# Expert weights loaded in parts during the output projection, and a column-split sum, in a streaming encoder step

### What does this kernel compute?

```python
def layer_tail(x, o_sb, o_dsa, g_sb, g_dsa, ...):
    merged = g_sb * (o_sb @ w_sb_branch) + g_dsa * (o_dsa @ w_dsa_branch)
    h = x + merged @ w_out                       # (544, 1024) @ (1024, 1024)
    return h + hier_moe(rms_norm(h, norm2_g), ...)

def hier_moe(h, w_group, w_router, w_gate, w_up, w_down):
    # top-1 group of 4, then top-2 of the 8 experts in it -> weights comb (row, 32)
    for each expert e:                           # float32
        hh = silu(x @ w_gate[e]) * (x @ w_up[e]) * comb[:, e]   # 1024 -> 256
        y += hh @ w_down[e]                                     # 256 -> 1024
```

### What does the change do?

Slot 4's gate and up are placed over `merged` in another layout, one quarter per prompt tile, and each quarter is loaded when that tile's output projection is done. Slot 6's halves of gate and up are each loaded when a tile's rows of `X` have been used, and its down weights likewise before the last tile. Expert 7 (slot 0 again) is loaded in two halves, the first on a new semaphore raised half way through gate/up of expert 0. The sample's sum is two matmuls of 256 columns into partitions 0 to 63 and 64 to 127 of one bank, rather than one of 512 columns; its rows of `h` are read and stored in two pieces to match. The sum of expert 29 moves behind the last down projection.

```diff
+        gu_by_tiles = merged[:, :, N_META:N_META + SEQ].rearrange("p k (f g c) -> p g k f c", f=2, g=2)
...
-        ys_sum = bank[2][0:2 * DEC, :]
+        ys_sum = [bank[2][2 * DEC * j:2 * DEC * (j + 1), 0:256] for j in range(2)]
...
+            def load_half(slot, e, g, half, arrived):
+                sp.dma_start(moe_gu[slot][:, 2048 * g + 1024 * half:2048 * g + 1024 * (half + 1)],
+                             (wg, wu)[g][bass.ds(e * P, P), 1024 * half:1024 * (half + 1)]).then_inc(arrived, 16)
+
+            def rows_used(i):
+                sp.wait_ge(h_out, 16 * (i + 1))
+                sp.wait_ge(tr_ready, T_X2 + 2 * (i + 1))
+                sp.wait_ge(ss2_ready, 2 * (i + 1))
+                sp.wait_ge(x2_ready, 2 * (i + 1))
+
             for i, t in enumerate(ORDER):
+                if i:
+                    rows_used(i - 1)
+                if i == 1:
+                    load_down(6, TURN[6], 0, dn_in[6])
+                elif i > 1:
+                    load_half(6, TURN[6], ORDER[i - 1] // 2, ORDER[i - 1] % 2, gu_in[6])
                 if i == NT - 1:
+                    sp.wait_ge(x2_stored[ORDER[1]], 16)
+                    sp.wait_ge(x2_stored[ORDER[3]], 16)
+                    load_down(6, TURN[6], 1, dn_in[6])
                     sp.wait_ge(pj_ready, pj_used[12])
                     load_gate_up(5, TURN[5], gu_in[5])
-                    sp.wait_ge(pj_ready, pj_used[13])
-                    load_gate_or_up(4, TURN[4], 0, gu_in[4])
-
                     sp.wait_ge(x2_ready, 2 * NT)
                     sp.dma_start(xn2_d[TOFF[t]:TOFF[t] + TOK[t], :], x2row[0:TOK[t], i % 2, :]).then_inc(x2_stored[t], 16)
                 sp.wait_ge(h_ready, i + 1)
                 dst = out["y_prompt"][P * t:P * (t + 1), :] if t < NT - 1 else hs_d
                 sp.dma_start(dst, X[0:TOK[t], t, :]).then_inc(h_out, 16)
-            load_gate_or_up(4, TURN[4], 1, gu_in[4])
-            for n in range(4, MS - 1):
-                for j in range(2):
-                    load_down(n, TURN[n], j, dn_in[n])
-
-            n = MS - 1
-            sp.wait_ge(tr_ready, T_X2 + 2 * NT)
-            sp.wait_ge(h_out, 16 * NT)
-            for i in (1, 3):
-                sp.wait_ge(x2_stored[ORDER[i]], 16)
+                if i:
+                    sp.wait_ge(pj_ready, J_WO[i] + 2)
+                    f, g = t // 2, t % 2
+                    w = (wg, wu)[g][bass.ds(TURN[4] * P, P), :].rearrange("p (k f c) -> p k f c", k=KT, f=2)
+                    sp.dma_start(gu_by_tiles[:, g, :, f, :], w[:, :, f, :]).then_inc(gu_in[4], 16)
+            for j in range(2):
+                load_down(4, TURN[4], j, dn_in[4])
+
             sp.wait_ge(gathers_sent, 1)
             for j in range(2):
-                load_down(n, TURN[n], j, dn_in[n])
-            sp.wait_ge(gath[0], 16)
-            load_gate_up(n, TURN[n], gu_in[n])
+                load_down(5, TURN[5], j, dn_in[5])
+            rows_used(NT - 1)
+            load_half(6, TURN[6], 1, 1, gu_in[6])
 
             for n in range(MS, NE + 1):
-                if n < NE:
+                if n == MS:
+                    sp.wait_ge(gu_half, 1)
+                    for g in range(2):
+                        load_half(0, TURN[n], g, 0, gu_in[0])
+                    sp.wait_ge(gu_ready, 1)
+                    for g in range(2):
+                        load_half(0, TURN[n], g, 1, gu_in[0])
+                elif n < NE:
                     sp.wait_ge(gu_ready, n - MS + 1)
...
             def add_sample(q, first, last, done):
-                nc.tensor.matmul(ys_sum, of_sample[:, q, :], Yb[:, q, :], start=first, stop=last,
-                                 skip_group_check=True).then_inc(done, 1)
+                for j in range(2):
+                    ins = nc.tensor.matmul(ys_sum[j], of_sample[:, q, :], Yb[:, q, 256 * j:256 * (j + 1)], start=first,
+                                           stop=last, skip_group_check=True)
+                ins.then_inc(done, 1)
...
-                pe.wait_ge(gu_in[n % MS], 32 * (n // MS + 1))
-                gate_up(n % 2, n % MS, gu_ready, gu_late if n == NE - 1 else None)
+                pe.wait_ge(gu_in[n % MS], 32 * (n // MS + 1) + (32 if n % MS in (4, 6) or n >= MS and n % MS == 0 else 0))
+                gate_up(n % 2, n % MS, gu_ready, gu_late if n == NE - 1 else None, n == 4, gu_half if n == 0 else None)
...
-                if n >= 2:
+                if 2 <= n < NE - 1:
                     add_sample_in_turn(n - 2)
...
-            for n in range(NE - 2, NE):
+            for n in range(NE - 3, NE):
                 add_sample_in_turn(n)
```

More of the change, by code:

```diff
@@ L389, in build @@
         of_sample = side[:, 640 + 2 * NBLK:640 + 2 * NBLK + 2 * 2 * DEC].rearrange("p (i s) -> p i s", i=2)
-        ys_rows = side[0:2 * DEC, 128:640]
+        ys_rows = side[:, 128:384]
         val_at = [v.rearrange("p (c v e) -> p c v e", c=2, v=3)
@@ L543, in build @@
         gu_late = sem("gu_late")
+        gu_half = sem("gu_half")
         of_sample_ready = sem("of_sample_ready")
@@ L767, in _ @@
+            for j in range(2):
+                load_down(4, TURN[4], j, dn_in[4])
             sp.wait_ge(gathers_sent, 1)
             for j in range(2):
-                load_down(n, TURN[n], j, dn_in[n])
-            sp.wait_ge(gath[0], 16)
-            load_gate_up(n, TURN[n], gu_in[n])
+                load_down(5, TURN[5], j, dn_in[5])
+            rows_used(NT - 1)
+            load_half(6, TURN[6], 1, 1, gu_in[6])
             for n in range(MS, NE + 1):
-                if n < NE:
-                    sp.wait_ge(gu_ready, n - MS + 1)
[L776 to L783, removed]
+                if n == MS:
[6 more added lines that the diff above has]
+                elif n < NE:
+                    sp.wait_ge(gu_ready, n - MS + 1)
+                    if n < NE - 1:
+                        load_gate_up(n % MS, TURN[n], gu_in[n % MS])
+                    else:
+                        for half, arrived in enumerate((gu_in[n % MS], gu_late)):
+                            for g in range(2):
+                                load_half(n % MS, TURN[n], g, half, arrived)
@@ L784, in _ @@
                 if n == MS + 2:
-                    sp.dma_start(ys_rows, hs_half).then_inc(hs_in, 16)
+                    for j in range(2):
+                        sp.dma_start(ys_rows[2 * DEC * j:2 * DEC * (j + 1), :], hs_half[:, 256 * j:256 * (j + 1)])\
+                            .then_inc(hs_in, 16)
                 if n > MS:
@@ L802, in _ @@
             sp.wait_ge(ys_ready, 1)
-            sp.dma_start(ys_half, ys_rows).then_inc(ys_out, 16)
+            for j in range(2):
+                sp.dma_start(ys_half[:, 256 * j:256 * (j + 1)], ys_rows[2 * DEC * j:2 * DEC * (j + 1), :]).then_inc(ys_out, 16)
             for q in range(2):
                 sp.wait_ge(y_out[q], NE // 2 * 16)
-            sp.wait_ge(ys_out, 16)
+            sp.wait_ge(ys_out, 32)
             sp.wait_ge(keys_out, 16 * 6 * (NT + 1))
@@ L1400, in x_to_width, with gate_up @@
                 last.then_inc(done, 1)
-            def gate_up(q, slot, done, late=None):
-                wv = moe_gu[slot].rearrange("p (g k c) -> p g k c", g=2, k=KT)
+            def gate_up(q, slot, done, late=None, by_tiles=False, half=None):
+                wv = gu_by_tiles if by_tiles else moe_gu[slot].rearrange("p (g k f c) -> p g k f c", g=2, k=KT, f=2)
                 for k in range(KT):
@@ L1409, in gate_up @@
                             bank[4 * q + 1][64 * f:64 * f + 64, 0:256].rearrange("p (g c) -> p g c", g=2),
-                            xgT[:, q, k % 4, k // 4, :], wv[:, :, k, P * f:P * (f + 1)], start=k == 0, stop=k == KT - 1)
+                            xgT[:, q, k % 4, k // 4, :], wv[:, :, k, f, :], start=k == 0, stop=k == KT - 1)
+                    if half is not None and k == KT // 2 - 1:
+                        last.then_inc(half, 1)
                 last.then_inc(done, 1)
@@ L2441, in _ @@
                 dve.wait_ge(o_step, MAX_OVER * 12)
-            dve.wait_ge(hs_in, 16)
+            dve.wait_ge(hs_in, 32)
             dve.wait_ge(ys_added, NE)
-            nc.vector.tensor_tensor(ys_rows, ys_rows, ys_sum, ALU.add).then_inc(ys_ready, 1)
+            nc.vector.tensor_tensor(ys_rows, ys_rows, bank[2][:, 0:256], ALU.add).then_inc(ys_ready, 1)
 _SHAPES = {
```

### Where does the old version spend its time?

One profiled execution on the slowest core, in us unless ns is written; L12 is line 12 of the kernel. 1 busy time (PEld: TensorE's weight loads), 2 busy tenths in 40 slices (PEclk: granted clock), 3 DMA queues, 4 the chain that ended last, 5 costly groups with the idle time before them and its releaser, 6 DMA issues.

```text
span 884.2 us, 11608 instructions
## 1 busy us (share of the span) xinstructions
PE 836.9 (95%) x4477; PEld 498.5 (56%) x4477; DVE 319.7 (36%) x917; ACT 233.6 (26%) x482; POOL 184.1 (21%) x225
## 2 busy tenths in 40 slices
PE   5999999999999999899999999999499999999996
PEld 2465344488665665576676676455355555555552
DVE  4322564999544442122232346445621111111111
ACT  3021233012233333234333360212112222222221
POOL 2214440000232332200000001100123333333332
PEclk9999999999999999999999999999689999999999
DMA  8621220213300200110304069613889999999994
GB/s 266 180 96 67 62 96 1 84 64 131 112 1 1 96 1 1 57 46 1 143 1 96 1 219 411 269 47 142 331 342 387 393 401 401 399 402 395 403 395 105
DMA packets 54935, 155.76 MB, mean 176 GB/s; under 512 B 15256, under 2 KB 17528, under 8 KB 46944
## 3 DMA queue, kind: packets, MB, share of 16 engines
q1 hardware_dynamic: 46304, 141.73, 42.4%
q0 software_dynamic: 8576, 13.28, 5.6%
HBM read 147.10 MB, written 15.99 MB: 184 GB/s over the span
## 4 chain that ended last, share of the span: by engine, by line
PE 86%; DVE 3%; POOL 3%; DMA 3%; ACT 2%; issue 2%; SPq 0%; POOLq 0%; DVEq 0%; ACTq 0%
PE quad L831 18%; PE pair L1162 9%; PE quad L1408 7%; PE pair L1408 7%; PE quad L1297 6%; PE pair L1025 5%; PE quad L899 3%; PE pair L1419 3%; PE quad L1419 3%; PE quad L1434 3%; PE pair L821 2%; PE quad L1119 2%; POOL arena L1881 2%; PE pair L946 1%; PE quad L1399 1%
## 5 line engine op out<-in xcount | busy, mean ns | idle before, releaser
L831 PE MATMUL quad<-ring_w,xnT 128*128 128x512 f32 (+1 forms) x192 | 79.3, 553 | 0.0
L1025 PE MATMUL pair<-xnT,ring_w 128*128 128x272 f32 x256 | 68.9, 404 | 0.9 <-POOLq L1887 0.9
L1162 PE MATMUL pair<-xnT,ring_w 128*128 128x272 f32 x256 | 65.8, 403 | 0.0
L1945 POOL DMA_INDIRECT out_y_prompt<-ring_w,idx x32 | 50.8, 1586 | 62.7 <-ACT ring_w L1758 60.8
L831 PE MATMUL quad<-xnT,ring_w 128*128 128x280 f32 (+1 forms) x256 | 60.6, 396 | 0.0
L1940 POOL DMA_INDIRECT ring_w<-xn_d,idx x32 | 33.2, 1038 | 106.7 <-PE quad L1399 51.0
L2187 DVE CUSTOM_DVE_ANT_0 arena<-quad,arena 128x528 f32<-128x528 f32 (+4 forms) x34 | 17.7, 521 | 103.9 <-PE quad L1217 60.9
L1162 PEld LDWEIGHTS pair<-xnT,ring_w 128*128 128x128 f32 x256 | 46.5, 189 | 15.3 <-issue 6.9
L1025 PEld LDWEIGHTS pair<-xnT,ring_w 128*128 128x128 f32 x256 | 45.7, 190 | 16.4 <-issue 7.9
L831 PEld LDWEIGHTS quad<-xnT,ring_w 128*128 128x128 f32 x256 | 48.2, 190 | 11.3 <-issue 0.8
L831 PEld LDWEIGHTS quad<-ring_w,xnT 128*128 128x128 f32 x192 | 34.3, 189 | 31.7 <-issue 26.1
(11 more groups left out here) (284 smaller groups left out, 1256.7 us busy)
## 6 DMA issues: line engine op xcount, KB each, us to landing
arena<-in_w_gate SPq DMA_DIRECT2D x23, 1024.0 KB
arena<-in_w_up SPq DMA_DIRECT2D x23, 1024.0 KB
arena<-in_w_down SPq DMA_DIRECT2D x40, 512.0 KB
ring_w<-in_w_in SPq DMA_DIRECT2D x8, 2048.0 KB, 8.6
ring_w<-in_w_down SPq DMA_DIRECT2D x20, 512.0 KB
xnT<-in_w_gate SPq DMA_DIRECT2D x4, 1024.0 KB
xnT<-in_w_up SPq DMA_DIRECT2D x4, 1024.0 KB
hreg<-in_w_gate SPq DMA_DIRECT2D x4, 1024.0 KB
```

Of the source, the lines that this page charges most:

```text
L831: last = nc.tensor.matmul(o, l, r, start=i == 0, stop=i == len(mms) - 1)
L1025: last = nc.tensor.matmul(bank[6 + job % 2][:, 0:hi - lo], chunk8(6 + cb // 4)[:, k, c0:c0 + P], xT[:, k, lo:hi], start=k == 0, stop=k == ...
L1162: last = nc.tensor.matmul(bank[6 + job % 2][:, 0:hi - lo], w[:, k, c0:c0 + P], rhs[:, k, lo:hi], start=k == 0, stop=k == kt - 1)
L1945: pool.indirect_dma_start(yp_half, bass.IndirectOffsetOnAxis(ap=rows, axis=0), Yb[:, q, :], None, bounds_check=2 * SEQ - 1, oob_is_err=Fal ...
```

### How long did it take before?

| | us |
|---|---|
| median of 3 runs | 883.45 (883.32 to 885.83) |
| profiled execution | 886.04 |
| its span | 884.2 |
| TensorE busy | 836.9 (95%) |
| VectorE / ScalarE / GpSimd busy | 319.7 / 233.6 / 184.1 |

### Did it help?

The kernel needs nearly the same time, 0.33% less.

| | before | after |
|---|---|---|
| median of 10 runs, us | 883.48 (880.86 to 886.35) | 880.47 (878.72 to 882.86) |
| ratio | | 0.9967, 95% interval 0.9951 to 0.9983 |
| profiled execution, us | 886.04 | 879.46 |
| its span, us | 884.2 | 877.7 |
| TensorE busy, us | 836.9 (95%) | 822.8 (94%) |

The kernel became 3.0 us faster, where 14 were forecast. The spans of the two profiled executions lie 6.5 us apart, since that of before was one of its slowest and that of after one of its quickest; the medians decide. In the experiments differences are worked out from the ratios, which can differ by up to 1 us from the difference of the two medians.

A forecast was written before the change was run, and what follows sets the result against it. The prediction took DMA's weight stream as the bound: TensorE would gain 18 us, but last weights near 856.5 us, the last down projection at 857.5 and the same tail give 869.5 us, 8 times in 10 between 865 and 875.

The forecast's parts named there:

- The sum in two column groups saves time on TensorE: Expert stage: splitting the sample's 1.02 us sum saves some 0.48 us per expert, period 6.78 us, 14.4 us over 30 periods.
- The stream caps the gain, and TensorE will wait for weights in the last experts: Expert stage: DMA caps TensorE's 18 us gain to some 14 to 15 us, with weight waits in the last few experts.
- Where the cap lies: End of expert stage: last down weights land near 856.5 us, last down projection starts at 857.5, tail ends near 869.
- The pace of the stream: Weight queue: 8.60 us per expert, from gate-weight issues at 731.36 and, twelve experts later, 834.61 us.
- The start: First refills: possible near 639 us; 1 MB then, 1 MB at 642.5, full pace from 647.3 us.
- The third: End of the weight stream: 24.3 experts' worth at 8.60 us from 647.3 puts the last down weights near 856.5 us.
- What 4 MB moved into the output projection are worth against the cap: Output projection: about 4 MB of loads move into its idle DMA stretch; the cap counts from the first refill, near 639 us.
- The first gather comes 3 to 4 us sooner: Before the expert stage: TensorE waits 5.19 us for the first gather; moving about 4 MB earlier gives 3 to 4 us back.
- The feared loss: SyncE queue: new loads and waits delay store and gathers 8 us, weight waits lower the clock: 887 us; slower: 0.02.
- The baseline: Whole kernel: starts from the 884.2 us span, last down projection at 872.47 and 11.7 us of tail.

### Why the prediction missed

The main cause: the change makes TensorE quicker than the weight stream, and the stream ends only some 4 us earlier than before (its last weights land at 865.4 us; in the kernel before 49 GB/s still flowed from 868 to 870). The kernel before had its last weights about 3 us ahead of the last down projection, which started at 872.47; about that lead is what the change could take. Of the 13 us that the change is worth when the stream is light, 10 are lost, and the profile after has 8.9 us of gate/up waiting for weights that no wait of the profile before has. With half of the down weights of experts 7 to 31 left out, the changed kernel's ratio to the kernel before fell from 0.9967 to 0.9855; the same cut left the kernel before at 1.0002.

The forecast had this cap, but put it 9 us too early. In what follows a refill is a load into a slot whose expert has been worked off; the first one is expert 7's.

- **The sum in two column groups saves time on TensorE: right, slightly over-sized.** The forecast was 0.48 us per expert and a period of 6.78 us; the trace has 0.42 and 6.84. The sum took 1.02 us before and 0.60 after. The Trainium skill (TensorEngine Tiling (Array Packing), Theoretical Speedup) gives up to a factor of two for a small dimension of 64. By it 1.02 us would become 0.51 at best, an estimate; the measured 0.60 lies near that.
- **The stream caps the gain, and TensorE will wait for weights in the last experts: right.** The waits begin at expert 25, counted from 0, and from there the experts come 8.53 us apart.
- **Where the cap lies: wrong, and this is the step that failed.** The forecast had the last weights in at 856.5 us. In the trace they are in at 865.4 (the last load is issued at 850.3 and takes 15.2 us), and the last down projection starts at 865.50, not 857.5. Three terms were mis-sized.

The pace of the stream was put at 8.60 us per expert, read between two issues of the queue in the kernel before. The queue of the weights moved these bytes from 660 to 840 us, before and after (packets, MB, share):

```profile
q1 hardware_dynamic: 11908, 64.66, 87.4%
q1 hardware_dynamic: 11908, 64.57, 87.0%
```

That is 359 GB/s, or 8.76 us for the 3.15 MB of an expert, in both kernels: the pace was too short for the kernel before as well, and over the 23 experts that were left at 660 us it makes 4 us. The issues probably misled because the queue was still filling where the interval began: it took the gate load before that one in 0.33 us, while the last one of the interval needed 4.32:

```profile
724.10 0.33 SPq L723 DMA_DIRECT2D arena<-in_w_gate  x1
```

The start was the second term. The first refill was put at 639 us and came at 640.87, and the stream was taken as full from 647.3 on, but from 648 to 660 us all queues together moved 339 GB/s, against 398 with the split sum alone. The refills had moved 5.65 MB by 660 us, where the forecast's sum has 6.9; 1.2 MB at 359 GB/s is over 3 us. Why the stream was slow in those 12 us, with its engines busy at a share of 0.99, stays open. The third is the end: 25 experts are 78.6 MB, 73.0 were left at 660 us, and at 359 GB/s they take 203 us, to 863. The last 2 us come from the run-down of the queue, which the forecast put at nothing: all queues together moved 288 GB/s between 860 and 864 us, and 23 between 864 and 868.
- **What 4 MB moved into the output projection are worth against the cap: nothing, as the forecast's sum had it.** It counted only from the first refill on. The stream moved more in the output projection and ran dry in return: 26 GB/s between 636 and 642 us, where the kernel before moved 314. With the split sum alone the stream was full there, and both kernels had moved 21.6 MB from 560 to 660 us. On that kernel, 2 MB of expert 6's gate and up weights left out, ahead of the first refill, changed nothing (0.9968 against 0.9969), and 2.1 MB of the down weights of experts 16 to 19 left out, behind it, gave 5.4 us (0.9908).
- **The first gather comes 3 to 4 us sooner: over-sized.** TensorE's wait for it went from 5.19 to 3.92 us, and gate/up of expert 0 starts 2.35 us earlier. With the split sum alone, and so with the loads of before, the wait was 4.42 us, so part of this is scatter between executions. With the new loads and the old sum the kernel took 1.1 us less (0.9988, 0.9977 to 0.9999).
- **The feared loss did not come.** The forecast's way to a slower kernel was that the new waits hold up the gathers by 8 us and that waits for weights lower TensorE's clock. The gather came sooner, and the granted clock was 1.00 from 660 to 864 us in the changed kernel, with waits of up to 1.96 us.
- **The baseline.** The sum started from the span of one execution that took 886.04 us, 2.6 above the median of 883.48, and gave its end within the span as the kernel's time, which is some 1.8 us more. The two slips nearly cancel, by luck.

The split sum alone took the kernel to 0.9969 of before, all of the change to 0.9967. Whether the new loads add up to 1 or 2 us on top of the sum is not settled: the trace of the changed kernel ends 1.4 us before that of the sum alone (877.7 against 879.1), the medians do not separate them.

### What carries over to other kernels?

When a queue feeds an engine from a ring of slots, find the first refill, the one that has to wait for a slot, and divide the bytes that come after it by the measured rate of that queue: that gives the earliest end. Here only fewer bytes behind that point moved it; an earlier refill, or a higher rate, would by the same sum. Filling the first set of slots sooner helps only as far as it brings that refill forward. Here the stream, at its full rate beside an engine that was always busy, was ahead by about 3 us at the end; cutting the engine's work was worth about that lead, and then the engine waited. Take the stream's pace from landings or from the bytes that its queue moves in a saturated stretch. The distance between two issues is too short while the queue is still filling: 8.60 us per expert in the kernel before, where the bytes say 8.76.

### What did the runs show of the hardware?

- One core's DMA held 397 or 398 GB/s from 660 to 840 us in every kernel here that had all of its refills. In the kernels before and after some 359 of it were weights, and 37 and 38 gathers and scatters. The Trainium skill (DMA: Bandwidth & Descriptors, Measured (HBM→SBUF, 128 partitions, SWDGE, issued from GpSimd)) has 425 GB/s for 16 MB with the pair's other core idle. The 398 measured here is 6% lower; it is of another queue, mixed with gathers and scatters.
- In the saturated stretch of the changed kernel, from 660 to 840 us, a 1 MB gate load takes 22.9 us from issue to landing (median). At 398 GB/s that is 9 MB, and at 8.76 us per expert the queue runs about two and a half experts ahead of what lands; both are estimates.
- Busy DMA engines moved less per busy share in the kernel with the new pieces. Between 580 and 600 us the changed kernel moved 105 GB/s at a share of 0.32, 328 per unit, while the kernel before moved 53 at 0.13, 408 per unit; the new pieces there are a quarter in 512-byte rows and a half load in 4 KB rows. Between 640 and 660 us it was 305 at 0.88 (347 per unit) against 365 at 0.94 (388) in the kernel with the sum alone. The cause was not isolated: no run changed the rows alone.
- TensorE's granted clock is 0.50, 1.2 GHz, between 636 and 640 us, after the routing's gaps (TensorE was busy 1.84 us of the 6 before 636, in the changed kernel). Gate/up of the first expert takes 5.59 us there, not 3.67; in the profile of the kernel before it took 6.61.
- Waits near the end lowered the clock in one profile and not in another. With 2.1 MB fewer down weights, gate/up of expert 29 waited 2.33 us for its weights, and the clock was 0.72 between 840 and 846 us. In the changed kernel five gate/ups in a row waited 1.37 to 1.96 us each, and the clock stayed at 1.00. Why it fell in the one is open.
